# Dilated window attention by even and odd tokens in head pairs, with bias lines on ScalarE's DMA queue

### Which function is being tuned?

```python
def _dilated_window_attention(q, k, v, bias_tab, window, dilation):
    # query t attends to keys t, t-d, ..., t-window
    ...
    logits = jnp.einsum("bnqrhe,bnkrhe->bnrhqk", qb, kb).astype(jnp.float32) * (HEAD_DIM ** -0.5)
    logits = jnp.where(mask, logits + bias, NEG_INF)
    ...
def _mixer(h, w_in, conv_w, w_conv_out, w_attn_out, w_o, rel_bias):
    ...
    y_conv = (cb * _causal_dwconv(cc * ch, conv_w)) @ w_conv_out
    ...
    alpha = jax.nn.softmax(jnp.stack(lses, axis=0), axis=0)
    o = jnp.sum(alpha[..., None] * jnp.stack(outs, axis=0), axis=0)
    y_attn = o.reshape(B, S, ATTN_OUT).astype(h.dtype) @ w_attn_out
    merged = jax.nn.sigmoid(g_conv) * y_conv + jax.nn.sigmoid(g_attn) * y_attn
    return merged @ w_o
```

### What does the change do?

Tokens of the first block are laid down by parity: tile 0 holds the even tokens and tile 1 the odd ones. A query tile of dilation groups 1 and 2 then needs only the key tile of its own parity, and group 0 needs both, so a head and tile has four key blocks. Attention of a layer goes in 8 pairs (two heads, one parity tile) with one home for the logits (S1) and one for the turned weights (pT1). On TensorE a group of three conv units has two places with attention work instead of five. The causal convolution reads its shifted inputs by parity. Bias lines go through memory in five rows a head and are loaded into three rotating homes on ScalarE's DMA queue. The last mixer works in token order: its normalised input is written with stride 2, and its values and the residual x go through memory once to be put in order. The product after the attention waits for the last chunk only at its last channel block.

```diff
-STEPS = 16
+PAIRS = 8
+AT2 = 2 * PAIRS
...
+BLOCKS = (((1, 0), (0, 0), (2, 0), (0, 1)), ((0, 0), (1, 1), (0, 1), (2, 1)))
+
+
+def width(s):
+
+    return (1 + s % 2) * P
...
+                if h == 1:
+                    gp.wait_ge(v2_done, 1)
+                    gp.dma_start(scr_v.rearrange("(p e) f -> p e f", e=2), m322[:, :].rearrange("p (e f) -> p e f", e=2))\
+                        .then_inc(v2_out, 16)
+                    gp.wait_ge(v2_out, 16)
+                    gp.dma_start(v2[:, :, :], scr_v.rearrange("(t p) f -> p t f", t=2)).then_inc(v2_in, 16)
+            gp.wait_ge(x_done, x_ready(6, 1, 1))
+            gp.wait_ge(std_done, STAT[("n", 7, 1)] + 1)
+            gp.wait_ge(xn_done, 28)
+            gp.dma_start(scr_x.rearrange("(p e) d -> p e d", e=2), x[:, :, :]).then_inc(rows_out, 16)
+            gp.wait_ge(rows_out, 16)
+            gp.dma_start(x[:, :, :], scr_x.rearrange("(t p) d -> p t d", t=2)).then_inc(rows_in, 16)
...
-            act.dma_start(x[:, :, :], a["x"].rearrange("b (t p) d -> (b p) t d", p=P)).then_inc(x_in, 16)
+            act.dma_start(x[:, :, :], a["x"].rearrange("b (p e) d -> (b p) e d", e=2)).then_inc(x_in, 16)
...
+            def pair_weights_out(l, n):
+
+                act.wait_ge(t_done, l * PAIRS + n + 1)
+                if n:
+                    act.wait_ge(av_done, l * PAIRS + n)
+                A(pT1[:, :].rearrange("p (b e q) -> p b e q", b=8, e=2), PT1, ACT.Copy).then_inc(pt_done, 1)
+
+            def pair_exps(l, n):
+
+                act.wait_ge(lg_done, l * PAIRS + n + 1)
+                for i in range(2):
+                    L = S1[:, i * 4 * P:(i + 1) * 4 * P]
+                    a_ = A(L, L, ACT.Exp, bias=negm[:, n % 4, i:i + 1], accum_out=ssum[:, n % 4, i:i + 1])
+                a_.then_inc(ex_done, 1)
...
+            def load_lines(l, h):
+
+                if h < 3:
+                    act.wait_ge(nl_done, (3 * l + 1) * 8 + 8)
+                else:
+                    act.wait_ge(sc_free, l * 2 * PAIRS + 4 * ((h - 3) // 2) + 3 + (h - 3) % 2)
+                if (l, h) == (0, 0):
+                    act.wait_ge(lines_out, 32)
+                act.dma_start(B1[:, h % 3, :].rearrange("p (g n) -> p g n", g=5),
+                              bass.AP(scr1.tensor, h * 256, [[1, P], [8 * 256, 5], [1, P]])).then_inc(line_full[h % 3], 16)
...
                 for j in range(4):
                     c = b + 18 + 3 * j
                     if j:
-                        weights_out(1, st0, 4 * j - 1)
-                    exps(1, st0, 4 * j)
-                    if j:
-                        chunk_high(l * 4 + j - 1, j - 1, oH1)
-                    exps(1, st0, 4 * j + 1)
-                    weights_out(1, st0, 4 * j)
+                        pair_weights_out(l, 2 * j - 1)
+                    pair_exps(l, 2 * j)
                     if j:
                         conv_high(j - 1)
                     after(c)
                     A(f1[:, :], prod[0], ACT.Copy).then_inc(cv_act, 1)
                     split(c + 3)
-                    exps(1, st0, 4 * j + 2)
                     after(c + 1)
                     A(f2[:, :], prod[1], ACT.Copy).then_inc(cv_act, 1)
-                    weights_out(1, st0, 4 * j + 1)
                     split(c + 4)
-                    weights_out(1, st0, 4 * j + 2)
-                    exps(1, st0, 4 * j + 3)
+                    pair_weights_out(l, 2 * j)
+                    for h in range(2 * j + 3, min(2 * j + 5, 8)):
+                        load_lines(l, h)
+                    pair_exps(l, 2 * j + 1)
+                    if j:
+                        chunk_high(l * 4 + j - 1, j - 1, oH1)
                     after(c + 2)
                     split(c + 5)
 
+                def last_weights():
+                    pair_weights_out(l, 7)
+                    conv_high(3)
+
+                def last_chunk():
+                    chunk_high(l * 4 + 3, 3, oH1)
...
+            def pair_logits(l, n):
+
+                c, e = divmod(n, 2)
+                dve.wait_ge(sc_done, l * PAIRS + n + 1)
+                if n:
+                    dve.wait_ge(t_done, l * PAIRS + n)
+                for i in range(2):
+                    if e == 0:
+                        dve.wait_ge(line_full[(2 * c + i) % 3], lines_no(l, 2 * c + i) * 16)
+                    h = slice(i * 4 * P, (i + 1) * 4 * P)
+                    V.scalar_tensor_tensor(
+                        S1[:, h].rearrange("p (b k) -> p b k", b=4), SC[:, h].rearrange("p (b k) -> p b k", b=4), HD ** -0.5,
+                        B1[:, (2 * c + i) % 3, (1 - e) * P:(5 - e) * P].rearrange("p (b k) -> p b k", b=4)[:, :, ::-1], ALU.mult, ALU.add)\
                         .then_inc(sc_free, 1)
-                    dve.drain()
-                    V.reduce_max(negm[:, s % 4, 0:1], S[:, s % 2, 0:3 * w], AX, negate=True).then_inc(lg_done, 1)
-                else:
-                    b = B2[:, h % 2]
-                    V.tensor_tensor(logits2(s), SC.rearrange("p (g n) -> p g n", g=2)[:, :, 256 - w:257],
-                                    b[:, :, ::-1] if w == 256 else b[:, :, w::-1], ALU.add).then_inc(sc_free, 1)
-                    dve.drain()
-                    V.reduce_max(negm[:, s % 4, :], logits2(s), AX, negate=True).then_inc(lg_done, 1)
-
-            def normalise(blk, st0, s):
-
-                w = width(blk, s)
-                dve.wait_ge(ex_done, st0 + s + 1)
-                if blk == 1:
-                    V.reciprocal(rinv[:, 0:1], ssum[:, s % 4, 0:1])
-                    dve.drain()
-                    L = S[:, s % 2, 0:3 * w]
-                    V.tensor_scalar(L, L, rinv[:, 0:1], None, ALU.mult).then_inc(nm_done, 1)
-                else:
-                    V.reciprocal(rinv[:, :], ssum[:, s % 4, :])
-                    dve.drain()
-                    for e in range(2):
-                        L = logits2(s)[:, e, 0:w]
-                        i = V.tensor_scalar(L, L, rinv[:, e:e + 1], None, ALU.mult)
-                    i.then_inc(nm_done, 1)
+                dve.drain()
+                V.reduce_max(negm[:, n % 4, :], S1[:, :].rearrange("p (i k) -> p i k", i=2), AX, negate=True)\
+                    .then_inc(lg_done, 1)
+
+            def pair_normalise(l, n):
+
+                dve.wait_ge(ex_done, l * PAIRS + n + 1)
+                V.reciprocal(rinv[:, :], ssum[:, n % 4, :])
+                dve.drain()
+                for i in range(2):
+                    L = S1[:, i * 4 * P:(i + 1) * 4 * P]
+                    v_ = V.tensor_scalar(L, L, rinv[:, i:i + 1], None, ALU.mult)
+                v_.then_inc(nm_done, 1)
...
+                def last_conv():
+                    conv(3, (2,))
+                    conv_low(3)
+
                 def last_chunk():
-                    conv(3, (0, 1, 2))
-                    conv_low(3)
                     chunk_low(l * 4 + 3, 3, oH1, oL1)
 
                 for j in range(4):
                     c = b + 18 + 3 * j
-                    logits(1, st0, 4 * j, l * 4)
+                    pair_logits(l, 2 * j)
                     if j:
-                        conv(j - 1, (0, 1))
-                    normalise(1, st0, 4 * j)
+                        conv(j - 1, (2,))
+                    pair_normalise(l, 2 * j)
+                    if j:
+                        conv_low(j - 1)
+                    split(c + 3)
+                    pair_logits(l, 2 * j + 1)
+                    split(c + 4)
+                    pair_normalise(l, 2 * j + 1)
                     if j:
                         chunk_low(l * 4 + j - 1, j - 1, oH1, oL1)
-                    logits(1, st0, 4 * j + 1, l * 4)
-                    if j:
-                        conv(j - 1, (2,))
-                    normalise(1, st0, 4 * j + 1)
-                    if j:
-                        conv_low(j - 1)
-                    logits(1, st0, 4 * j + 2, l * 4)
-                    split(c + 3)
-                    normalise(1, st0, 4 * j + 2)
-                    logits(1, st0, 4 * j + 3, l * 4)
-                    split(c + 4)
-                    normalise(1, st0, 4 * j + 3)
                     after(c + 2)
                     dve.wait_ge(cv_act, (l * 4 + j + 1) * 2)
-                    V.tensor_tensor(cpad[:, :, 4:], prod[2].rearrange("p (c t) -> p c t", c=2),
-                                    f2[:, :].rearrange("p (c t) -> p c t", c=2), ALU.mult)
+                    for m in range(2):
+                        V.tensor_tensor(by_parity(m, 4), prod[2][:, m * T:(m + 1) * T].rearrange("p (e n) -> p e n", e=2),
+                                        f2[:, m * T:(m + 1) * T].rearrange("p (e n) -> p e n", e=2), ALU.mult)
+                    dve.drain()
+                    conv(j, (0, 1))
...
-            def logits_pair(st0, s):
-
-                if s:
-                    pe.wait_ge(sc_free, st0 + s)
-                for e, g in ((0, 0), (0, 2), (0, 1), (1, 0), (1, 2), (1, 1)):
```

(165 more changed lines are left out.)

241 lines of the change are left out of this document (102 added, 139 removed).

### What does the profiler show before the change?

How to read it: one execution, slowest core, us unless ns; L and a number is a source line. 1 busy time by engine, 2 the same in 40 slices (tenths; PEclk the granted TensorE clock), 3 DMA queues, 4 the chain that set the end, 5 groups by cost and what they waited for, 6 DMA issues and landing times.

```text
span 2038.2 us, 28922 instructions
## 1 busy us (share of the span) xinstructions
PE 2009.3 (99%) x11661; PEld 1730.9 (85%) x11661; DVE 1437.0 (71%) x1824; ACT 1017.1 (50%) x1282; POOL 37.0 (2%) x78
## 2 busy tenths in 40 slices
PE   7999999999999999999999999999999899999998
PEld 7788788999888878888899998887888798998887
DVE  5887788778787677767887876555645579756554
ACT  4444544544644464445455446445644657646443
POOL 0000000000000000000000000000000000000000
PEclk9999999999999999999999999999999999999999
DMA  9787698649687758758865676554755444566552
GB/s 327 255 281 246 205 300 255 158 153 315 198 282 248 258 180 292 244 193 276 288 191 165 221 255 224 189 185 149 223 186 187 151 141 133 185 202 200 186 186 83
DMA packets 355929, 438.04 MB, mean 215 GB/s; under 512 B 9571, under 2 KB 323371, under 8 KB 355796
## 3 DMA queue, kind: packets, MB, share of 16 engines
q1 hardware_dynamic: 350592, 420.51, 63.2%
q0 software_dynamic: 4160, 14.23, 3.2%
q10 hardware_dynamic: 1044, 1.46, 0.2%
HBM read 435.05 MB, written 1.11 MB: 214 GB/s over the span
## 4 chain that ended last, share of the span: by engine, by line
PE 93%; DVE 2%; ACT 2%; DVEq 1%; DMA 1%; issue 0%; SPq 0%; ACTq 0%
PE PC L1869 7%; PE PC L1871 7%; PE PA L1869 7%; PE PC L1870 7%; PE PA L1871 7%; PE PA L1870 7%; PE PB L1869 6%; PE PB L1871 6%; PE PB L1870 6%; PE PA L1862 5%; PE PA L1863 4%; PE PA L1864 4%; PE PC L1900 3%; PE PC L1862 2%; PE PC L1864 2%; PE PC L1863 2%
## 5 line engine op out<-in xcount | busy, mean ns | idle before, releaser
L1228 DVE TENSOR_TENSOR lo<-raw,hi 128x2048 fp32r<-128x2048 f32 x274 | 626.6, 2288 | 216.3 <-ACT hi L733 215.4
L733 ACT ACTIVATE hi<-raw 128x2048 fp32r<-128x2048 f32 x277 | 529.5, 1912 | 252.5 <-PE PC L1871 109.1
L1254 DVE SCALAR_TENSOR_TENSOR acc<-raw,cs,acc 128x256 f32<-128x256 f32 x448 | 217.0, 484 | 34.9 <-issue 1.3
L1869 PE MATMUL PA<-hi,nn 128*128 128x512 f32 (+1 forms) x528 | 209.7, 397 | 6.7 <-DVE nn L1336 5.6
L1862 PE MATMUL PA<-nn,hi 128*128 128x256 f32 x720 | 209.0, 290 | 2.2 <-ACT q L1130 1.3
L1871 PE MATMUL PA<-hi,nn 128*128 128x512 f32 (+1 forms) x528 | 205.2, 389 | 0.0
L1870 PE MATMUL PA<-lo,nn 128*128 128x512 f32 (+1 forms) x528 | 204.9, 388 | 0.0
L1863 PE MATMUL PA<-nn,lo 128*128 128x256 f32 x720 | 203.6, 283 | 0.0
L1864 PE MATMUL PA<-nn,hi 128*128 128x256 f32 x720 | 203.4, 282 | 0.0
L1869 PE MATMUL PB<-hi,nn 128*128 128x512 f32 x400 | 157.4, 394 | 0.5 <-DVE nn L1336 0.5
L1871 PE MATMUL PB<-hi,nn 128*128 128x512 f32 x400 | 155.9, 390 | 0.0
(11 more groups left out here) (326 smaller groups left out, 3970.4 us busy)
## 6 DMA issues: line engine op xcount, KB each, us to landing
raw<-in_w_in SPq DMA_DIRECT2D x90, 1024.0 KB, 5.9
raw<-in_ada_w SPq DMA_DIRECT2D x66, 1024.0 KB, 6.5
raw<-in_ffn_w_gate SPq DMA_DIRECT2D x88, 512.0 KB, 4.1
raw<-in_ffn_w_up SPq DMA_DIRECT2D x88, 512.0 KB, 5.7
raw<-in_ffn_w_down SPq DMA_DIRECT2D x44, 1024.0 KB, 5.2
raw<-in_ffn_w SPq DMA_DIRECT2D x88, 512.0 KB, 4.8
raw<-in_ffn_w SPq DMA_DIRECT2D x22, 1024.0 KB, 4.8
raw<-in_w_o SPq DMA_DIRECT2D x12, 1024.0 KB, 6.8
```

What stands on the lines that cost most here:

```text
L733: A(paired(n, parts_of(n)[0]), raw_of(n), ACT.Copy).then_inc(hi_done, 1)
L1228: V.tensor_tensor(paired(n, l), raw_of(n), paired(n, h.bitcast(F32)), ALU.subtract).then_inc(lo_done, 1)
L1254: i = V.scalar_tensor_tensor(o, w[:, k, :], cs[:, k:k + 1], o, ALU.mult, ALU.add)
L1869: MM(o, xl, wh[:, c0:c0 + w], start=first, stop=False, skip_group_check=True)
```

### How long did it take before?

| | before |
|---|---|
| median of 3 runs | 2040.14 us (2039.32 to 2042.45) |
| span of the profiled execution | 2038.2 us (28922 instructions) |
| TensorE matmul busy | 2009.3 us, 99% |
| VectorE busy | 1437.0 us, 71% |
| ScalarE busy | 1017.1 us, 50% |
| GpSimd busy | 37.0 us, 2% |
| chain that ended last | TensorE 93%, VectorE 2%, ScalarE 2% |
| low-part subtraction on VectorE, 128x2048 | 274 times, 2288 ns each |
| high-part copy on ScalarE, 128x2048 | 277 times, 1912 ns each |
| granted TensorE clock, mean | 1.000 |

### Did it help?

The kernel now needs 1.4% more time.

The changed kernel takes 2069.67 us (median of 4 runs, 2066.84 to 2070.53) against 2040.56 us (2039.32 to 2042.45) for the kernel before. The ratio is 1.0139, with a 95% interval of 1.0125 to 1.0153: 29 us slower, where 14 us faster was forecast.

What follows compares the result with a forecast made beforehand. TensorE was taken to bound the first mixers' units, with no idle time before its streaming matmuls. A gain of 2 us a chunk, 16 us over eight, less 2 us, gave 2040 - 14 = 2026 us, range 2019 to 2035.

Steps and rivals of the forecast that it cites:

- The gain on TensorE: Attention woven into the first mixers' units: about 7.7 us a chunk falls to about 5.6, 16 us over eight chunks.
- The parts of a pair: TensorE attention, two pairs a chunk: logits 0.85 to 1.0 us a pair; per chunk 32 turns 1.36, 32 attends about 2.0.
- 36 attending passes: TensorE attention of a chunk before the change: 36 passes, at 0.81 us for 12, put at about 2.3 us.
- the last term of the sum: 2 us taken off for strided writes and last mixer's values, copies of rows and values through memory, and occasional waits.
- the condition that no new wait appears: First mixers' units: shortening TensorE's own attention instructions shortens the kernel, provided no new wait arises.
- The strongest way to the other side: Pairs' single homes: late VectorE low part or bias line makes each of 16 wait over 1 us, about 2046 us.

### Why was the prediction wrong?

**The main cause.** The change moved the bias lines of a head to 8 KB apart in memory. Loads that read them in pieces of 512 bytes into 128 partitions took 10.8 us in place of 5.7 us, total DMA traffic fell to about a third while they ran, and the weights came late. With nothing altered but that distance, 1 KB for 8 KB, the kernel took 2032.85 us and not 2069.67 us: the distance costs 36.8 us. With lines 9 KB apart, and the on-chip tiles moved back to where they start in the kernel before, it took 2025.56 us.

**The gain on TensorE was right.** The forecast had attention fall from 7.7 to 5.6 us a chunk (two heads of each dilation group), 16 us over eight chunks; the trace has 7.5 and 5.6 us. The parts of a pair were given as up to 1.0 us for logits, 0.68 us for turns and 1.0 us for attending, and the trace has 0.97, 0.59 and 1.03 us. Two slips are small: 36 attending passes at 0.81 us for 12 are 2.4 us and not 2.3, and 32 are 2.2 us and not 2.0. With both costs mended the kernel is 15.0 us faster than the kernel before (2025.56 against 2040.57 us), and the forecast was 14 us. Compared by when each streaming matmul starts, the two attention stages of that kernel give back 7.4 us each and the last mixer costs 1.0 us.

**The step that failed** is the last term of the sum, "I take off 2 us ... for a wait now and then", and with it the condition that no new wait appears. The forecast priced what the change adds as copies and short waits and gave no term to the new loads of bias lines, whose pieces had become half as long and lay 8 KB apart. Before, a load of 384 KB took 7.1 us; the new ones, with fewer bytes, took 10.8 us each. Around the first three of a layer the DMA engines moved 114 to 117 GB/s, where the same kernel with the lines side by side moves 303 to 356 GB/s. TensorE waited 24.0 us for the low parts of weights in 7 waits, and around the long ones the clock fell: right after one of 2.9 us, from 320.6 to 323.7 us, the granted clock was 0.50, which is 1.2 GHz. In the profiled executions the changed kernel is 38.4 us longer than the one with the lines side by side, 23.5 us of it idle time of TensorE and 14.9 us longer busy time for the same matmuls. The page "TensorE: Matmul & The Clock Gate" of the Trainium skill, section "What's actually happening", describes such a loss of clock after idle time, and the trace agrees in that the clock is 1.00 in the same stretches when nothing waits.

**The strongest way to the other side was the wrong one.** It feared that the weights of the softmax or a late bias line would keep TensorE waiting in the pairs, at about 2046 us. VectorE waited 0.3 us for a bias line in the whole execution. Without any load of lines the kernel took 2031.91 us, which leaves no room for waits in the pairs. The loads hurt a bystander, the weights, and three of the eight in a layer fall into the query and key units, where all DMA together moves 269 to 318 GB/s even without any line load. It matters less who issues them: on GpSimd's queue, all else equal, the kernel took 2057.09 us and the wait moved to the start of the mixer, 9.9 us in each of the two.

**A second cost was not thought of at all.** The padded input of the convolution grew by 32 bytes, and every tile behind it moved by 32, among them one of the four homes that the weights rotate through. A gap of 32 unused bytes in the kernel before made it 6.7 us slower (2047.56 against 2040.9 us). Another 32 bytes in the changed kernel, which put that home back at a multiple of 64, made it 6.0 us faster (2063.71 us). Matmuls that stream from the moved home against an unmoved operand go from 389 to 396 ns; where both operands had moved alike they stay at 390 ns.

**The sum.** From 2040.6 us, pairs and the rest of the change take off 15.0, the addresses add 7.3 (2032.85 less 2025.56, lines mended in both), and the distance of the lines adds 36.8: 29.1 us, which is what was measured. This sum closes by construction, because its terms are the steps from one kernel to the next along a chain of four. What stands apart from it is that other runs price the addresses at 6.7 us (in the kernel before) and 6.9 us (2032.79 less 2025.91, a head's lines read in one run of 4608 bytes in both), and all line loads at 37.8 us.

**What stays open.** Why 8 KB is slow and 1 KB or 9 KB is not was not shown. That the five lines then fall on one part of the memory would fit, but it is only argued, and other distances weren't tried. Nor was the kernel before, whose lines lie 12 KB apart in pieces of 1 KB, tried with another distance. Why a matmul is slower when its two operands start 32 or 64 bytes apart modulo 128 is open as well, and one thing does not fit the simple picture: with the gap in the kernel before, matmuls of 512 columns in the query and key units, neither of whose operands had moved, stepped 231 ns apart and not 236 ns.

### What carries over to other kernels?

A change that adds small loads is to be priced by what they do to the other streams of the DMA engines. A table in memory that many partitions read in pieces should not have its rows 8 KB apart; here a row padded to 9 KB was enough. When a tile changes its size, look at where the tiles behind it start: keep the two operands of a matmul at the same start modulo 128 bytes, as they were in the kernel before, and suspect the addresses when stages slow down that the change doesn't touch. If a stage that has little spare DMA time shows TensorE waiting, follow the waits back to the transfer before blaming the engine that issued it.

### What did the runs show of the hardware that was not expected?

- Loads of 640 pieces of 512 bytes into 128 partitions landed in 10.8 to 12.9 us with the five source rows 8 KB apart, and in 5.6 to 5.7 us with the rows 1 KB or 9 KB apart or in an unrelated tensor. While a slow one on ScalarE's queue ran, all traffic together was 100 to 117 GB/s, against 303 to 356 GB/s in the same stretches with a fast one. Slow ones on GpSimd's queue left 48 and 149 GB/s in two stretches.
- All 128 partitions reading the same 5 KB, or pieces starting at any multiple of 4 bytes, cost nothing that could be measured (2032.85 and 2033.10 us against 2032.10 us).
- Where the two operands of a matmul start on the chip relative to each other matters. Both at a multiple of 128 bytes, a matmul of 512 columns took 389 to 390 ns. With either of the two moved by 32 bytes, it took 395 to 396 ns, and with both moved alike, 390 ns. With all tiles behind one point moved by 64 bytes the kernel was 2.5 us slower than with them at their old place. The page "SBUF — State Buffer" of the Trainium skill, section "Operand start alignment", gives a rule on legality only and says that its runs timed nothing; these do.
- Logits whose products alternate between the two halves of the rows (partitions 0 to 63 and 64 to 127) got through more columns in less time: four passes of 256 and eight of 128 columns (2,048 in all) took 0.97 us, where before six passes of 256 (1,536 in all), not strictly alternating, took 1.01 us. That products of the two halves overlap would explain it; this was not tried by itself.
